# Two modulation chunks moved by one place in the router stretch, and constant products in its last waits

## The edit

In PE's list alone:

- chunk 22 moves from behind the logits' transposes to the place of the 6 constants ahead of the sum of squares; these constants go from there;
- chunk 23 moves from ahead of the wait for `routed` 4 to the old place of chunk 22;
- `ada_columns()` for the last batch moves from behind the last transposes to the old place of chunk 23, and 6 constants stand behind it;
- 4 constants are added between the mask's transposes and the wait for `routed` 5, and 4 between the prefix products and the wait for `routed` 6.

The lists of ACT, DVE, SP and POOL are the same.

```diff
@@ -1293,7 +1293,7 @@
-            keep_busy(6, 1)
+            ada_step(22)
             norm_sums(1, T)
...
@@ -1307,7 +1307,7 @@
             m.then_inc(S("router_ps"), 1)
-            ada_step(22)
+            ada_step(23)
             pe.wait_ge(S("routed"), 3)
...
@@ -1319,21 +1319,23 @@
                 m.then_inc(S("htm_ps"), 1)
-            ada_step(23)
+            ada_columns()
+            keep_busy(6, 1)
             pe.wait_ge(S("routed"), 4)
             for tt in range(2):
                 m = nc.tensor.transpose(PB[7][:, tt * E:(tt + 1) * E], mkT[:, tt * P:(tt + 1) * P], ident[0:E, 0:E])
             m.then_inc(S("router_ps"), 1)
+            keep_busy(4, 1)
 
             pe.wait_ge(S("routed"), 5)
...
+            keep_busy(4, 1)
             pe.wait_ge(S("routed"), 6)
             for tt in range(2):
                 m = nc.tensor.transpose(PB[6][0:E, tt * P:(tt + 1) * P], pos[:, tt, :], ident)
             m.then_inc(S("router_ps"), 1)
-            ada_columns()
```

## The program it belongs to

```
mod = silu(c) @ w_ada + b_ada                     # 6 vectors of 1024, also for the second block (ada_w_2)
x   = x + mod[2] * mixer(...)
h2  = rmsnorm(x, norm2_w) * (1 + mod[4]) + mod[3]
aff = softmax(h2 @ w_router)                      # 256 tokens x 16 experts
gate, idx = top_k(aff.T, 32)                      # each expert takes its 32 best tokens
xe  = h2[idx]                                     # then silu(xe @ w_gate) * (xe @ w_up) @ w_down, scaled, added back
x   = x + mod[5] * expert_ffn
```

## Where the time went without the edit

| | |
|---|---|
| median of 3 runs | 1748.86 us (1747.17 to 1749.41) |
| the profiled execution | 1748.61 us |
| its span, first to last instruction | 1746.8 us |
| PE busy | 1653.4 us, 95% of the span |
| DVE, ACT busy | 879.2 us (50%), 547.0 us (31%) |
| HBM read | 523.81 MB, 300 GB/s over the span |
| mean granted clock of TensorE | 0.987 |

### Its profile

One profiled execution on the slowest core, in us unless ns is written; L12 is line 12 of the kernel. 1 busy time (PEld: TensorE's weight loads), 2 busy tenths in 40 slices (PEclk: granted clock), 3 DMA queues, 4 the chain that ended last, 5 costly groups with the idle time before them and its releaser, 6 DMA issues.

```text
span 1746.8 us, 30486 instructions
## 1 busy us (share of the span) xinstructions
PE 1653.4 (95%) x13036; PEld 1262.9 (72%) x13036; DVE 879.2 (50%) x1720; ACT 547.0 (31%) x947; POOL 59.3 (3%) x112
## 2 busy tenths in 40 slices
PE   6999999999999898988999999999999999999998
PEld 3789867566555555555555556968999998699998
DVE  4414554324652211211221125996888787787776
ACT  3224422311410100000000003456555554474443
POOL 0000000100000000000000000000000000000000
PEclk9999999999999999999999999999999999999999
DMA  9953667999999999999999999563454452745430
GB/s 386 370 225 121 260 271 326 382 423 425 424 424 425 424 425 425 424 425 425 424 424 424 425 425 373 211 222 139 171 194 176 161 203 85 292 172 184 176 143 24
DMA packets 65590, 526.58 MB, mean 301 GB/s; under 512 B 6459, under 2 KB 15931, under 8 KB 28353
## 3 DMA queue, kind: packets, MB, share of 16 engines
q1 hardware_dynamic: 51312, 471.18, 66.5%
q0 software_dynamic: 14160, 53.70, 7.6%
HBM read 523.81 MB, written 1.05 MB: 300 GB/s over the span
## 4 chain that ended last, share of the span: by engine, by line
PE 71%; DMA 20%; DVE 7%; ACT 2%; issue 1%; SPq 0%; DVEq 0%; ACTq 0%
PE bank L897 70%; DMA big<-in_w_exp_gate 7%; DMA big<-in_w_exp_down 7%; DMA big<-in_w_exp_up 3%; DMA big<-in_w_ada 1%; DVE big L2932 1%; DVE w_lo L2321 1%; DMA big<-in_ada_half 1%; DMA big<-in_ada_w 1%; DVE big L2321 1%; DVE big L2989 1%; ACT w_hi L2140 0%; DVE big L3064 0%; DVE big L3048 0%; DVE big L2803 0%
## 5 line engine op out<-in xcount | busy, mean ns | idle before, releaser
L897 PE MATMUL bank<-big 128*32 128x352 f32 (+12 forms) x7432 | 963.0, 413 | 75.6 <-DMA big<-in_w_exp_down 22.4
L897 PEld LDWEIGHTS bank<-big 128*32 128x32 f32 (+6 forms) x7432 | 580.1, 142 | 436.5 <-issue 279.0
L2321 DVE TENSOR_TENSOR w_lo<-big,w_hi 128x1024 fp32r<-128x1024 f32 x212 | 257.5, 1221 | 125.3 <-ACT w_hi L1874 54.9
L897 PE MATMUL bank<-h_lo,w_hi 128*128 128x256 f32 (+1 forms) x1040 | 298.2, 287 | 0.0
L897 PE MATMUL bank<-h_hi,w_hi 128*128 128x256 f32 (+1 forms) x896 | 258.1, 288 | 7.2 <-DVE h_lo L2352 3.3
L897 PE MATMUL bank<-h_hi,w_lo 128*128 128x256 f32 (+1 forms) x896 | 255.9, 286 | 0.0
L897 PEld LDWEIGHTS bank<-h_lo,w_hi 128*128 128x128 f32 x1040 | 200.8, 193 | 0.7
L2321 DVE TENSOR_TENSOR big<-big 128x256 f32<-128x256 f32 (+6 forms) x219 | 112.8, 522 | 151.7 <-ACT big L2116 128.4
L897 PEld LDWEIGHTS bank<-h_hi,w_hi 128*128 128x128 f32 x896 | 172.4, 192 | 10.7 <-issue 5.5
L897 PEld LDWEIGHTS bank<-h_hi,w_lo 128*128 128x128 f32 x896 | 172.5, 193 | 0.9 <-issue 0.2
L2281 ACT ACTIVATE w_hi<-big 128x1024 fp32r<-128x1024 f32 x120 | 127.0, 1058 | 146.9 <-PE bank L897 146.9
(11 more groups left out here) (266 smaller groups left out, 1372.0 us busy)
## 6 DMA issues: line engine op xcount, KB each, us to landing
big<-in_w_exp_gate SPq DMA_DIRECT2D x64, 1408.0 KB, 21.5
big<-in_w_exp_up SPq DMA_DIRECT2D x64, 1408.0 KB, 21.4
big<-in_w_exp_down SPq DMA_DIRECT2D x48, 1536.0 KB, 21.7
big<-in_mlp_w SPq DMA_DIRECT2D x32, 2048.0 KB, 7.8
big<-in_w_in SPq DMA_DIRECT2D x17, 2048.0 KB, 8.5
big<-in_u_w POOLq DMA_DIRECT2D x64, 512.0 KB, 9.3
big<-in_w_ada SPq DMA_DIRECT2D x12, 2048.0 KB, 13.3
big<-in_ada_w SPq DMA_DIRECT2D x12, 2048.0 KB, 9.2
```

The costliest lines, as they stand in the source:

```text
L897: return nc.tensor.matmul(o, l, r, start=start, stop=stop)
L2321: return V.tensor_tensor(o, a, b, op)
```

## A guess before measuring

It took PE's router stretch to set the expert stage one for one: -0.6 us if the clock holds, +1.5 taken with the fall, so 1748.86 + 1.5 = 1750.4 us. Own range 1749.2 to 1752.7, whole range 1747.3 to 1753.2.

## Measured

The edit hardly moved the run time (+0.16%).

| | before | after |
|---|---|---|
| median of 20 executions | 1748.43 us (1745.64 to 1751.50) | 1750.64 us (1747.52 to 1757.84) |
| ratio to before | | 1.0016, 95% interval 1.0009 to 1.0022 |
| profiled execution, span | 1748.61 us, 1746.8 us | 1751.15 us, 1749.3 us |
| TensorE clock, mean | 0.987 | 0.988 |

The changed kernel is slower by 0.16% (2.8 us by the ratio, 2.2 by the medians), within the 0.2% of the forecast's "within" and clear of zero. The forecast was 1750.4 us.

The account below looks back on a forecast made before the run.

Parts of the forecast that it names:

- within: Whole kernel: the time stays within 0.2% (3.5 us) of no change; chance 0.79.
- Chunk 22 ahead of the sums, +0.51: Ahead of the sum of squares: a 1.85 us chunk replaces 1.34 us of constants, so all that follows is 0.51 us late.
- ACT's batch copy behind the token copies, PE idle 1.9 us: Behind the last token transposes: the columns wait for ACT's batch copy, ending at 308.54, so PE idles 1.9 us.
- Mask transposes +2.49 at 2.4 GHz: Router stretch: after idling, columns and six constants, these transposes stand at 310.75 instead of 308.26, the first 0.51 included.
- 4 + 4 constants, +0.5 and +0.45, and the columns gone, -0.81: Last two waits ahead of the gather: constants add 0.5 and 0.45 us, columns gone from behind the last transposes save 0.81.
- The clock falls in the idle stretch, around 309: Router stretch: PE's 1.9 us idling and narrow columns bring a clock fall around 309 us, sooner than before.
- For about half as long as before, so +1.1, more likely than as long, +2.8: First expert step's end: a low stretch half of 6.8 us moves it +1.1, one as long +2.8; the short is likelier.
- The taken +1.5: First expert step's end: value taken between +1.1 and +2.8, nearer the lower; bounds -0.6 and +4.5.
- DMA: nothing: Expert loads: loads 4 and 5 issue sooner, but the queue runs dry ahead of load 8 instead; no gain taken.
- Rival 1: Router stretch: the clock holds, as the constants are there to make it; -0.6 us, 1748.3 us; chance 0.2.
- 1.9 us is nearest to 2.12: Reason for the fall: the new idle stretch is nearest to the 2.12 us one ending at 42.96, followed by clock 0.50.
- Rival 2: Router stretch: the clock falls, constants don't lift it and the gather runs low too; +4.5 us, 1753.4 us; chance 0.12.

Follow-up runs that it names:

- ACT first: Changed kernel with ACT's copy of the last batch ahead of its eight token copies, nothing else: 1744.34 us, ratio 0.9976 to the kernel before.
- idle stretch filled: Changed kernel with 8 constants ahead of the last batch's columns and none behind them, ACT's order kept: 1746.78 us, ratio 0.9990 to the kernel before.
- moves alone: Changed kernel without its 6 + 4 + 4 constants, only chunks and columns moved: 1751.44 us, ratio 1.0016 to the kernel before.
- without the six, again: Second run of the changed kernel without the six constants behind the columns, 4 + 4 kept: 1754.65 us, ratio 1.0037 to the kernel before.
- load 4 late: Changed kernel with SP holding expert load 4, and with it load 5, back until the search is over: 1751.11 us, ratio 1.0021 to the kernel before.
- columns last: Kernel before with one constant in each of the last two waits and the narrow columns moved behind the gather: 1749.02 us, ratio 1.0001.
- constants alone: Kernel before with 4 + 4 constants added in the last two waits; chunks, columns and the six constants stay: 1746.48 us, ratio 0.9988.
- without the six constants: Changed kernel without the six constants behind the columns, 4 + 4 kept; its first run: 1754.65 us, ratio 1.0031 to the kernel before.

## Review

### Why the prediction was right

The mechanism was right: ACT's late copy makes PE idle, the clock falls there, and the end of the first expert step moves by what the low level costs. The closeness of the number, 1750.4 against 1750.64, is in part luck. The forecast started from a median of 1748.86, 0.4 us above the one measured with the change, and that hid most of a term taken too low (how long the clock stays low).

- *Chunk 22 ahead of the sums, +0.51.* Confirmed, a little dearer: from the last residual operation to ACT's square root it is 2.83 us after and 2.14 before, +0.69. The experiments with the chunk in this new place all have 2.83 or 2.84.
- *ACT's batch copy behind the token copies, PE idle 1.9 us.* Confirmed: 1.79, and the engine and line that end it are those named.
- *Mask transposes +2.49 at 2.4 GHz.* Confirmed as far as it can be read. The kernel with ACT first shows the part that is not ACT's: +0.8. In the changed kernel the columns start 17.07 us behind the last residual operation; with the 2.33 us that they and the six constants take in the kernel with ACT first, the mask transposes would stand at 19.4, +2.7. They came 4.9 us later (21.6 against 16.7); the other 2.2 are the low level's, which is the step on the clock below.
- *4 + 4 constants, +0.5 and +0.45, and the columns gone, -0.81.* Confirmed at 2.4 GHz by the kernel with ACT first: from the mask transposes to those of the positions 2.78 us instead of 1.70, +1.08, and from there to the gather 0.13 instead of 1.04, -0.91.
- *The clock falls in the idle stretch, around 309.* Confirmed, at 308.0, 0.1 us behind its end. *For about half as long as before, so +1.1, more likely than as long, +2.8.* This step was mis-sized: it was low for 6.8 us in both profiles, and the first expert step's end, by the issue of load 8, moved by 2.95 and 2.7 us, the long case. The constants are dense, but they did not lift the level at once. The taken +1.5 was too low: the measured difference is +2.8 by the ratio, +2.2 by the medians.
- *DMA: nothing.* Confirmed. The first pause did not vanish but moved to the place ahead of load 8, as the forecast said: 0.34 busy from 319.8 to 323.6, and 0.48 from 336.3 to 339.3, against 0.46 and 0.74 in the earlier trace rows. Load 8 came 2.2 us later than at 319.37, and behind 352 us the stream runs at the same 425 GB/s.
- *Rival 1, the clock holds.* It did not with the 1.79 us of idling, in any of the six profiles that have it; it did in the kernel that fills them. By the Trainium skill, "TensorE: Matmul & The Clock Gate", section "Why this matters for your kernels", the clock should have held through that gap. The measurements decide: in this stretch it doesn't. Elsewhere it can: a stretch of the changed kernel and one of the kernel with the idle stretch filled stay at 1.00 (each with the window behind it). So the forecast's reading, low after every idle stretch over 2 us, is true of the kernel before but is no rule either:

```profile
578.12 0.64 PE L897 MATMUL bank<-big 128*32 128x256 f32 x8 [1.87 <-DMA big<-in_w_exp_down]
578.10:584.40 6.30, 2.73 (x44) 1.28 (x48) 1.01 (x3) 1.96 (x5) 0.00 (x0) 1.00 1.01 427
572.79 1.07 PE L897 MATMUL bank<-big 128*32 128x256 f32 x16 [2.35 <-DMA big<-in_w_exp_down]
572.80:578.70 5.90, 2.56 (x40) 1.08 (x40) 0.50 (x2) 1.45 (x4) 0.00 (x0) 1.00 1.02 430
```

The forecast was right on the fall, then, but its reason, that 1.9 us is nearest to 2.12, was weaker than it looked.
- *Rival 2, low through the gather, +4.5.* Not seen in the two profiles of the changed kernel, but in three others: load 8 moved by +3.7 us (moves alone), +6.1 (without the six, again) and +8.7 (load 4 late). So its price can be twice the forecast's. That it is also what happens in the tenth of the changed kernel's executions at +8 to +10 us is argued from their times only.

### What to carry to other kernels

Before work is shifted between an engine's waits, look up on the engine that serves it where the serving instruction stands in its own order: here one ACT copy behind eight others turned a gain of 4 us into a loss of 2. A constant product has to stand where the engine would idle; behind the idle stretch it came too late to keep the clock, and whether it then helps to lift it again these runs leave open. When a small wait ends on the chain of work, ask what it does to the clock of the work that comes next, because that can cost more than the wait: here 3.3 us against 1.8. And compare single executions from a common point just ahead of the change: the low stretches elsewhere in the kernel move from one execution to the next.

### What the runs showed of the hardware that was not expected

In the router stretch an idle stretch of 1.79 us brought TensorE from 2.4 to 1.2 GHz in six profiles of six, each time in it or within 0.9 us of its end (308.0, 307.6, 307.3, 310.3, 308.4 and 310.2 us). The length of the idling alone doesn't decide: 1.87 and 2.35 us of it elsewhere were followed by 6.3 and 5.9 us at 1.00, and in the kernel before and with the columns last the clock fell (312.4 and 310.6) with no wait of PE longer than 0.3 us in the 4 us ahead. Once at 1.2 GHz, products that were held at 2.4 GHz in other kernels (the same gather, at 1.00 with the constants alone) did not always bring the higher level back: it stayed away for 17.1 us twice and 20.5 us once, with hardly a gap in PE's work, and for 6.8 us in three other profiles that had the idle stretch. So the same work can run at either level, here for up to 20.5 us at the low one. The level at its start is no sure sign: in the first profile without the six constants the gather began at 0.50 and was at 1.00 from 317.2 on.
